# Modulation products spread anew over the MLP and the first ffn of a two-block transformer kernel

### Which function is being tuned?

```python
# end of the first block
h = rmsnorm(x, norm_mlp[layer])
x = x + jnp.square(jax.nn.relu(h @ w_up[layer])) @ w_down[layer]
return rmsnorm(x, norm_final)

# second block
cond = jax.nn.silu(c)
mod = (cond @ ada_w[l] + ada_b[l]).reshape(B, N_SUBLAYERS, 3, D_MODEL)
h = modulate(x, norm_g[l, 0], mod[:, 0, 0], mod[:, 0, 1])
x = x + 0.5 * mod[:, 0, 2][:, None, :] * swiglu(h, ffn1_w1[l], ffn1_w3[l], ffn1_w2[l])
h = modulate(x, norm_g[l, 1], mod[:, 1, 0], mod[:, 1, 1])
...
```

### What does the change do?

It changes which stage takes which units. Before, up0, down0, up1, down1 and the first ffn up stage took 16, 16, 8, 14 and 18 units; after, 8, 16, 8, 14 and 26. In the ffn, VectorE now takes the units of an iteration in two portions, one between the two halves of the iteration (MOD_MID) and one at its end (MOD_END), and ScalarE's loads follow the same lists. The turns, the reductions, late_sum and late_root get other places in their engines' lists, and the waits that guard banks 4 and 5 get the counts that belong to them.

```diff
--- before.py
+++ after.py
@@ -382,9 +382,10 @@
                 return (gsig2 if n == 1 else gsig)[:, c, :]
             return (gsig3 if n == 1 else gsig2)[:, c, :]
 
-        MOD_UP0 = [2, 2] + [1] * 12 + [0, 0]
+        MOD_UP0 = [1] * 8 + [0] * 8
         MOD_UP1 = [0] * 4 + [1] * 8 + [0] * 4
-        MOD_FFN = [0, 0] + [2] * 8 + [0, 0]
+        MOD_MID = [(0, 0), (48, 50), (54, 56), (60, 62), (66, 68), (0, 0)]
+        MOD_END = [(46, 48), (50, 54), (56, 60), (62, 66), (68, 72), (0, 0)]
 
         UNITS = [(1, (2 * a, 2 * a + 1, 2 * a + 4, 2 * a + 5)) for a in range(2)]
         UNITS += [(i, range(2 * a, 2 * a + 2)) for i in (2, 3) for a in range(4)]
@@ -838,7 +839,7 @@
             def turn_modulation(b):
 
                 pe.wait_ge(mod_added, KD * (b + 1))
-                pe.wait_ge(x_ready, X_BEFORE_DOWN["down0"] + 6 if b >= 2 else X_BEFORE_DOWN["out1"] + 6)
+                pe.wait_ge(x_ready, X_BEFORE_DOWN["down1" if b >= 4 else "down0" if b >= 1 else "out1"] + 6)
                 if b >= 1:
                     pe.wait_ge(mod_summed, b)
                 for m in range(KD):
@@ -1154,8 +1155,8 @@
                             mm.then_inc(w_used, 1)
 
                 turn = lambda b: lambda: turn_modulation(b)
-                turns = ({2: {1: turn(0)}, 3: {0: lambda: late_sum(0), 3: lambda: (turn_modulation(1), late_spread(0))}},
-                         {0: {3: turn(2)}, 1: {3: turn(3)}, 3: {3: turn(4)}})[h]
+                turns = ({3: {1: lambda: (turn_modulation(0), late_sum(0)), 3: lambda: late_spread(0)}},
+                         {0: {3: turn(1)}, 1: {3: turn(2)}, 3: {1: turn(3)}})[h]
                 for i in range(4):
                     blocks(i, i == 0, turns.get(i, {}))
 
@@ -1192,8 +1193,8 @@
 
                 if f == 0 and h == 0:
                     turn = lambda b: lambda: turn_modulation(b)
-                    turns = {0: {3: turn(5)}, 1: {3: turn(6)}, 3: {0: lambda: late_sum(1), 3: turn(7)},
-                             5: {0: lambda: late_spread(1), 3: turn(8)}}
+                    turns = {0: {3: turn(4)}, 1: {3: turn(5)}, 3: {0: lambda: (late_sum(1), turn_modulation(6))},
+                             4: {3: turn(7)}, 5: {0: lambda: late_spread(1), 3: turn(8)}}
                     for i in range(n):
                         blocks(i, i == 0, turns.get(i, {}))
                     return
@@ -1246,10 +1247,10 @@
                  lambda m: pe.wait_ge(ma_m if m < 2 else ma_sig, 8) if m in (0, 1, 6, 7) else None)
             up(0)
             down("down0", hidhi, hidlo, up_ready, 0, lambda m: pe.wait_ge(up_relu, 12 + m + 1) if m < 4
-                 else pe.wait_ge(mod_summed, 2) if m < 6 else pe.wait_ge(root_ready, 1))
+                 else pe.wait_ge(mod_summed, 1) if m < 6 else pe.wait_ge(root_ready, 1))
             up(1)
             down("down1", hidhi, hidlo, up_ready, 16,
-                 lambda m: pe.wait_ge(up_relu, 28 + m + 1) if m < 4 else pe.wait_ge(mod_summed, 5) if m < 6
+                 lambda m: pe.wait_ge(up_relu, 28 + m + 1) if m < 4 else pe.wait_ge(mod_summed, 4) if m < 6
                  else pe.wait_ge(x_ready, 16 + m + 1))
             norm(3)
             ffn(0, 2)
@@ -1602,7 +1603,7 @@
 
             def up(h):
                 u0 = 16 * h
-                counts, unit = ((MOD_UP0, ADA_SLOTS), (MOD_UP1, 32 + ADA_SLOTS))[h]
+                counts, unit = ((MOD_UP0, ADA_SLOTS), (MOD_UP1, 24 + ADA_SLOTS))[h]
                 for n in range(16):
                     if n % 2 == 0:
                         sc.wait_ge(up_mm, 8 * h + n // 2 + 1)
@@ -1656,9 +1657,8 @@
                             high(AT[f"f{f + 1}up{h}"] + SLOTS + q, i)
                 if f == 0 and h == 0:
                     for i in range(6):
-                        chunks(i, (min(58 + 4 * max(0, i - 2), 72), min(58 + 4 * max(0, i - 1), 72)))
-                        if i == 0:
-                            load_modulation(56, 58)
+                        ahead = lambda units: (min(units[0] + ADA_SLOTS, 72), min(units[1] + ADA_SLOTS, 72)) if units[1] else units
+                        chunks(i, ahead(MOD_MID[i]))
                         if i < 2:
                             late_squares(1, 4 * i, 4 * i + 4)
                         elif i == 3:
@@ -1667,6 +1667,7 @@
                         elif i == 5:
                             sc.wait_ge(lt_all, 2)
                             sc.activation(rstd[:, :], ps[:, 7, :], ACT.Copy).then_inc(root_ready, 1)
+                        load_modulation(*ahead(MOD_END[i]))
                     return
                 chunks(0)
                 with sc.Fori(1, 6 - h) as i:
@@ -1752,9 +1753,9 @@
             highs_of_rows("out1", 2)
             plain_highs(1, [AT["out1"] + DOWN_K["out1"] - k + SLOTS for k in range(TAIL["out1"], 0, -1)])
             up(0)
-            highs_and_modulation("down0", 16 + ADA_SLOTS, 32 + ADA_SLOTS)
+            highs_and_modulation("down0", 8 + ADA_SLOTS, 24 + ADA_SLOTS)
             up(1)
-            highs_and_modulation("down1", 40 + ADA_SLOTS, 56, 3)
+            highs_and_modulation("down1", 32 + ADA_SLOTS, 46 + ADA_SLOTS, 3)
             norm(3, [AT["down1"] + DOWN_K["down1"] - k + SLOTS for k in range(TAIL["down1"], 0, -1)])
             ffn_up(0, 0)
             sc.wait_ge(mod_turned, 8)
@@ -2237,15 +2238,15 @@
                                           ALU.mult))
 
             def up(h):
-                counts, unit = ((MOD_UP0, 0), (MOD_UP1, 32))[h]
-                sums = ({8: 0, 15: 1}, {2: 2, 6: 3, 15: 4})[h]
+                counts, unit = ((MOD_UP0, 0), (MOD_UP1, 24))[h]
+                sums = ({12: 0}, {2: 1, 6: 2, 13: 3})[h]
                 for n in range(16):
                     c, at = n % 4, 16 * h + n + 1
                     ve.wait_ge(up_relu, at)
                     if n >= 4:
                         ve.wait_ge(up_ready, at - 4)
                     ve.tensor_tensor(tmp[:, c, :], st[:, c, :], st[:, c, :], ALU.mult).then_inc(up_t, 1)
-                    if h == 0 and n == 12:
+                    if h == 0 and n == 13:
                         late_root(0)
                     if n not in sums:
                         modulation(unit, unit + counts[n])
@@ -2262,11 +2263,12 @@
             def ffn_up(f, h):
                 u0 = 22 * f + 12 * h
 
-                def chunks(i, first=False):
+                def chunks(i, first=False, middle=lambda: None):
                     at = lambda c: i * 2 + (u0 + c + 1)
                     for c in range(2):
                         ve.wait_ge(ff_sig, at(c))
                         ve.tensor_tensor(tmp[:, c, :], ps[:, c, :], st[:, c, :], ALU.mult).then_inc(ff_m1, 1)
+                    middle()
                     for c in range(2):
                         if c == 0:
                             ve.wait_ge(ff_u, i + (11 * f + 6 * h + 1))
@@ -2283,20 +2285,23 @@
                         ve.tensor_tensor(pick(hidlo), tmp[:, 2 + c, :], pick(hidhi).bitcast(F32), ALU.subtract)\
                           .then_inc(ff_ready, 1)
                 if f == 0 and h == 0:
-                    sums = {0: 5, 1: 6, 3: 7, 5: 8}
+                    sums = {0: 4, 1: 5, 3: 6, 4: 7}
+
+                    def middle_of(i):
+                        modulation(*MOD_MID[i])
+                        if i == 5:
+                            modulation_sum(8)
+
                     for i in range(6):
-                        chunks(i, i == 0)
+                        if i == 4:
+                            late_root(1)
+                        chunks(i, i == 0, lambda: middle_of(i))
                         if i in sums:
                             modulation_sum(sums[i])
-                        if i == 0:
-                            modulation(54, 56)
                         if i < 2:
                             for m in range(max(1, 4 * i), 4 * i + 4):
                                 late_add(1, m)
-                        elif i == 4:
-                            late_root(1)
-                        if 1 <= i < 5:
-                            modulation(52 + 4 * i, 56 + 4 * i)
+                        modulation(*MOD_END[i])
                     return
                 chunks(0, True)
                 with ve.Fori(1, 6 - h) as i:
@@ -2342,11 +2347,11 @@
             mix_last("mixa1", [partb[:, k, :] for k in range(KD)], mixhi1, [mixlo1[:, k, :] for k in range(KD)])
             down("out1", None, 1)
             up(0)
-            modulation(16, 32)
+            modulation(8, 24)
             split_small(1)
             down("down0")
             up(1)
-            modulation(40, 54)
+            modulation(32, 46)
             down("down1", None, 3)
             norm(3)
             ffn(0, mod[:, 16:24])
```

### What did one profiled run look like?

How to read it: one execution, slowest core, us unless ns; L and a number is a source line. 1 busy time by engine, 2 the same in 40 slices (tenths; PEclk the granted TensorE clock), 3 DMA queues, 4 the chain that set the end, 5 groups by cost and what they waited for, 6 DMA issues and landing times.

```text
span 2095.2 us, 25918 instructions
## 1 busy us (share of the span) xinstructions
PE 2017.7 (96%) x9460; PEld 1580.9 (75%) x9460; DVE 929.8 (44%) x1500; ACT 731.8 (35%) x1213; POOL 786.3 (38%) x333
## 2 busy tenths in 40 slices
PE   7999899999999999999899999999889999999999
PEld 5778555588878888888688888774656888888887
DVE  5763655433752454456562105576982333111111
ACT  5233455433431242343213224525444333222221
POOL 3364321144444344433443453230122433444442
PEclk8999999999999999999999999997999999999999
DMA  6345021134767467536443433230021433343441
GB/s 164 91 115 137 20 55 37 35 91 111 200 165 200 119 181 187 145 95 180 133 101 90 100 101 71 61 81 21 21 61 41 101 96 80 96 104 86 101 100 61
DMA packets 156614, 211.16 MB, mean 101 GB/s; under 512 B 15432, under 2 KB 133736, under 8 KB 156392
## 3 DMA queue, kind: packets, MB, share of 16 engines
q1 hardware_dynamic: 140672, 166.37, 32.0%
q10 hardware_dynamic: 15848, 43.51, 6.9%
HBM read 206.69 MB, written 2.10 MB: 100 GB/s over the span
## 4 chain that ended last, share of the span: by engine, by line
issue 55%; PE 22%; POOL 20%; ACT 1%; DVE 1%; ACTq 0%; POOLq 0%; DVEq 0%
POOL wlo L558 20%; PE ps L594 7%; PE ps L595 7%; PE ps L596 7%; DVE xT L2195 0%; DVE st L1828 0%; POOL rkT L576 0%; POOL rkT L573 0%; POOLq L562 0%; DVE hlo L1822 0%; POOLq L553 0%; POOL retlo L578 0%; PE ps L649 0%; PE ps L637 0%; ACT xrow L1783 0%
## 5 line engine op out<-in xcount | busy, mean ns | idle before, releaser
L558 POOL TENSOR_TENSOR wlo<-raw,whi 128x1024 fp32r<-128x1024 f32 (+1 forms) x317 | 771.0, 2448 | 1249.5 <-ACT whi L1293 1220.8
L594 PE MATMUL ps<-hhi,whi 128*128 128x512 f32 x1488 | 596.1, 401 | 5.6 <-DVE hlo L1822 3.0
L595 PE MATMUL ps<-hlo,whi 128*128 128x512 f32 x1488 | 583.7, 392 | 0.0
L596 PE MATMUL ps<-hhi,wlo 128*128 128x512 f32 x1488 | 583.7, 392 | 0.0
L1293 ACT ACTIVATE whi<-raw 128x1024 fp32r<-128x1024 f32 x309 | 316.3, 1053 | 398.8 <-PE ps L596 364.3
L594 PEld LDWEIGHTS ps<-hhi,whi 128*128 128x128 f32 x1488 | 282.2, 190 | 77.7 <-issue 19.0
L596 PEld LDWEIGHTS ps<-hhi,wlo 128*128 128x128 f32 x1488 | 281.8, 189 | 59.9
L595 PEld LDWEIGHTS ps<-hlo,whi 128*128 128x128 f32 x1488 | 282.1, 190 | 56.1 <-issue 1.4
L594 PE MATMUL ps<-hidhi,whi 128*128 (+1 forms) x608 | 236.9, 390 | 3.0 <-DVE mod L2222 3.0
L596 PE MATMUL ps<-hidhi,wlo 128*128 (+1 forms) x608 | 236.5, 389 | 0.0
L595 PE MATMUL ps<-hidlo,whi 128*128 (+1 forms) x608 | 236.5, 389 | 0.0
(11 more groups left out here) (374 smaller groups left out, 2457.2 us busy)
## 6 DMA issues: line engine op xcount, KB each, us to landing
raw<-in_ffn_w SPq DMA_DIRECT2D x264, 256.0 KB, 3.8
raw<-in_w_in SPq DMA_DIRECT2D x154, 256.0 KB, 4.0
trig<-in_ada_w ACTq DMA_DIRECT2D x72, 512.0 KB, 4.4
raw<-in_w_up SPq DMA_DIRECT2D x64, 256.0 KB, 3.9
raw<-in_w_down SPq DMA_DIRECT2D x64, 256.0 KB, 4.1
raw<-in_w_out SPq DMA_DIRECT2D x32, 256.0 KB, 3.9
xrow<-in_x ACTq DMA_DIRECT2D x4, 512.0 KB, 6.4
raw<-in_cmp_k_w SPq DMA_DIRECT2D x8, 256.0 KB, 3.8
```

Source lines behind the costliest of these rows:

```text
L558: last = pool.tensor_tensor(lo, src, hi.bitcast(F32), ALU.subtract)
L594: pe.matmul(out_, lhi, rhi, start=first, stop=False)
L595: pe.matmul(out_, lhi, rlo, start=False, stop=False)
L596: return pe.matmul(out_, llo, rhi, start=False, stop=last)
```

### What were the times without the change?

| what | value |
|---|---|
| median of three runs | 2089.99 us (2089.19 to 2096.15) |
| the profiled execution | 2097.18 us, its span 2095.2 us |
| TensorE matmul busy | 2017.7 us, 96% of the span |
| VectorE, ScalarE, GpSimd busy | 929.8, 731.8, 786.3 us |
| modulation loads | 72 of 512 KB, median 4.4 us from issue to landing |
| accumulating product L2216 into Pb, into PT | mean 1735 ns x35, 1531 ns x28 |

### Did it help?

The edit hardly moved the run time (-0.32%).

The changed kernel took 2086.65 us (median of nine runs, 2082.41 to 2090.59) beside 2091.96 us for the kernel before (median of nine runs of the same comparison, 2089.19 to 2097.48). The ratio is 0.9968, with a 95% interval of 0.9952 to 0.9983: faster by 5.3 us, a third of the 15.5 us that were forecast, and above the upper end of the range.

A forecast was written before the change was run, and what follows sets the result against it. TensorE, streaming weight slabs, sets the pace; only waits inside its own queue cost time. Waits of 12.7 us plus 3.4 us of clock make 16.1 us, less about 1 us for new waits: 2074.5 us, between 2068 and 2084.

The forecast's parts named there:

- 12.7 us of waits: Four long TensorE waits between 520 and 1080 us (3.5, 3.1, 3.1, 3.0 us); each would find its data ready.
- 3.4 us of clock: Half-speed work in the stretches with the late sum and the last turn, costing about 1.4 and 2.0 us, would go.
- about 1 us: Allowance left in the forecast for new small waits of TensorE.
- the late sum's wait: TensorE waits 3.1 us for the last addition into late_c; placing late_sum a quarter later would remove it.
- the clock fall behind it: Stretch with the late sum: 6.0 us at half speed; what isn't idle of it costs about 1.4 us.
- two waits of down stages on a reduced block: Part of the 3.0 us that three down stages together wait for a reduced modulation block; reductions ahead of bank users remove it.
- the one on ScalarE's queue in the ffn: Ffn iterations: old portion held ScalarE's queue 6.66 and 6.90 us, mostly survived; two smaller portions should hold it less at once.
- The old waits there: Ffn: last block's turn waits 3.5 us for VectorE, late norm's spread 3.1 us for the reciprocal; both would go.
- The other side that the prediction named: Ffn: paired loads through two slots delay ScalarE; TensorE starves some 4 us in each of five iterations; 2097 us, slower, 0.04.

### Why was the prediction right in direction and wrong in size?

The forecast was 15.5 us less (its terms, 12.7 us of waits and 3.4 us of clock less about 1 us, come to 15.1); 5.3 us less were measured. The gain comes from the late sum of the first up stage, which stands behind a wait of 3.1 us no longer. Most of the rest was lost in the ffn, where the modulation loads now hold ScalarE's queue ahead of what TensorE needs: it waits 10.5 us for weights there.

**The MLP gave more than its term.** The prediction had 3.1 us for the late sum's wait, 1.4 us for the clock fall behind it and 2.4 us for two waits of down stages on a reduced block, 6.9 us together. The profiled executions show 10.0 us: the norm ahead of the ffn starts at 877.55 us instead of 887.56. All three waits are gone. The term that was mis-sized is the clock. In the kernel before TensorE waits from 583.13 to 586.23 us, and its windows of 1 us (stretch, length, busy time, granted clock, DMA share, GB/s) are:

```profile
585.00:586.00 1.00, 0.00 (x0) 0.55 1.02 225
586.00:587.00 1.00, 0.77 (x4) 0.50 0.98 242
...
591.00:592.00 1.00, 1.00 (x4) 0.54 0.00 0
```

The clock fell to half at about 585.1 us, late in the wait, and stayed there until about 591.9, so 5.7 us of work ran at half speed and lost 2.9 us. The prediction took the whole wait for a part of the slow time. With nothing moved but the late sum the first up stage took 82.5 us instead of 88.5, which is these 2.9 us and the 3.1 us of waiting. In the changed kernel it took 81.6 us (527.17 to 608.74 us); the further 0.9 us is one turn fewer in that stage (a turn is 1.03 us of TensorE in the trace), which the ffn has to make instead. Such falls of the clock do not come in every execution, as the last section shows, and the prediction took a sum that it had read from an execution of 2097.18 us off a median of 2089.99.

**One moved call is worth the whole measured gain.** The kernel before, with nothing but the late sum of the first up stage placed a quarter of an iteration later, took 0.9969 of the time before (0.9951 to 0.9988); the whole change took 0.9968. With the sum put back at its old place the changed kernel took 0.9991 (0.9974 to 1.0008), which can't be told from the time before. Emptying the first up stage from 16 units to 8 shortens the wait at the old place from 3.1 to 1.0 us, but moving the sum takes it away without that.

**The step that failed is the one on ScalarE's queue in the ffn.** The old portion of four units held that queue for 6.66 and 6.90 us and TensorE mostly bore it; the prediction held that two smaller portions "should hold it less at once", and left about 1 us for new waits. The old waits there did go (3.5, 3.1 and 1.2 us; one of 1.3 us for another turn came), as the new places of the root and the turns should make them, but TensorE now waits 10.5 us for the low parts of weights, in three of six iterations. The end portion was no smaller than the old one: it still has four units, with two slots, and two more units stand in the middle. Its last two products wait for a load that is issued only when its first two have freed the slots. The portion took 8.5, 13.8 and 15.0 us on VectorE, and ScalarE, which issues these loads in order, was held 7.57, 11.26 and 13.03 us.

A portion of that length is not new. In the kernel before, the four took 7.5, 13.0, 14.1 and 22.7 us and waited for loads as well, as here in the second of them (timeline: start, length, line, operation, and in brackets the idle time before it and what ended it):

```profile
962.68 4.80 DVE L2216 SCALAR_TENSOR_TENSOR PT<-trig,vec,PT 128x1024 f32<-128x1024 f32 x2
973.04 2.67 DVE L2216 SCALAR_TENSOR_TENSOR PT<-trig,vec,PT 128x1024 f32<-128x1024 f32 x2 [5.57 <-DMA trig<-in_ada_w]
```

No wait of TensorE was for a low part there. What is new is where the loads stand in ScalarE's list: before, behind the sigmoids of an iteration and ahead of its first weight copies; since the change, four of them ahead of the next sigmoids and the two middle ones ahead of the weight copies, so both come too late. The chain can be followed in the timelines after the change: loads done at 970.6 us, sigmoids at 970.68, middle loads to 975.55, weight copies at 975.65, and TensorE busy only 8.03 of the 10 us from 971. The worst hole, 4.30 of 10 us busy at a granted clock of 0.71 from 1001 us, follows the longest hold of 13.03 us. The last end portion took 13.5 us too, but with only two loads left to issue it held ScalarE for 3.67 us, and TensorE did not wait for a weight.

**That this is the cause was tested from two sides.** With the reload of the last two units of each end portion left out, and all products kept, the three starvations became one of 2.0 us and the kernel took 0.9900 of the time before (0.9870 to 0.9931), about 14 us less than the change. With all loads kept but those of this stage issued from SyncE, so that ScalarE never waits for a product, the starvations vanished and the kernel took 0.9926 (0.9897 to 0.9955), about 9 us less than the change, although the portions still took 9.7 to 12.9 us on VectorE. What is left there is VectorE's own lateness: one turn waits 4.3 us for its sum. With only the first two weight copies moved ahead of the middle loads the starvations shrank to 0.4 us, but turns waited 6.9 us, and the kernel took 0.9952 (0.9930 to 0.9974), which can't be told from the change. So the wait for loads inside the portion reaches TensorE mostly through ScalarE's queue; the rest of it reaches TensorE as turns that wait for VectorE. Putting the four loads back behind the sigmoids, with all else as changed, was not tried.

**The other side that the prediction named was the right mechanism at the wrong price.** It said that pairs of loads through two slots would make ScalarE late and starve TensorE by some 4 us in each of five iterations, for 2097 us. It came in three iterations with 10.5 us, and it took the ffn's gain, not the MLP's too. It stood in the prediction only as a case of 4%; as a cost that takes part of the gain it should have widened the range.

**Why the products in the portion take long** is read from the trace and was not tried: an accumulating product takes 1.28 us where GpSimd rests, and 3.23 us at 959.44 us, most of it within GpSimd's four subtractions in a row from 950.86 to 961.59 us. The Trainium skill, "SBUF — State Buffer", section "Who interferes with whom", says that a VectorE instruction with two SBUF inputs contends with a GpSimd instruction that reads SBUF; these figures agree, as the product reads the slot and the sum. This is not new with the change either: at 987.82 us the kernel before has a product of 3.23 us beside a subtraction. That late copies, and the subtractions behind them, make the next portion later still is likely, but no run shows it.

**Left open.** What the MLP part would give alone was not measured cleanly: with the eight units put in the second up stage instead of the ffn, and the old ffn, the kernel took 0.9961 (0.9946 to 0.9976), but half of the MLP's gain was lost in that second up stage. With the loads in ScalarE's queue, neither place that was tried for these eight units is free.

### What carries over to other kernels?

A portion of work with more units than buffers that stand loaded for it waits for a transfer inside itself, and an engine that issues those transfers in order waits with it. Whether that costs anything depends on what stands behind them in that engine's list: the portion was as long in the kernel before, and starved nothing. So before moving loads in a queue, list what stands behind them there, and ask when each of those is needed: here it was sigmoids and weight copies that TensorE needed within the same iteration. And try the smallest part of a change by itself: moving one call past a wait of 3.1 us was worth as much as the whole of it.

### What did the runs show of the hardware?

A short idle of TensorE can cost more than itself: a wait of 3.1 us cost 6.0 us in one stage (88.5 us, and 82.5 us with nothing changed but the place of the late sum), as 5.7 us of work behind it ran at a granted clock of 0.50. Behind a wait of 1.0 us at the same place, in the changed kernel with the sum put back, the window of 10 us had a clock of 0.83. The fall isn't certain, though: an ffn with waits of 3.5, 3.1 and 1.0 us ran at a granted clock of 1.00 through all three of them and took 148.2 us, while one with waits of 3.5, 3.1 and 1.2 us had windows down to 0.66 and took 152.3 us. So a term for the clock belongs into a sum as a range, here from nothing to 2.9 us for a wait of some 3 us.
